# Row writes ahead of row fetches, and the load of the sorted expert sums moved to the last unit

**Trace summary.** How to read it: one execution, slowest core, us unless ns; L and a number is a source line. 1 busy time by engine, 2 the same in 40 slices (tenths; PEclk the granted TensorE clock), 3 DMA queues, 4 the chain that set the end, 5 groups by cost and what they waited for, 6 DMA issues and landing times.

```text
span 1373.0 us, 76894 instructions
## 1 busy us (share of the span) xinstructions
PE 1337.8 (97%) x35943; PEld 1165.6 (85%) x35943; DVE 449.9 (33%) x835; ACT 318.4 (23%) x530; POOL 42.1 (3%) x61
## 2 busy tenths in 40 slices
PE   8999999999999789999999999999999999998998
PEld 6888888888888689999988888988998888887876
DVE  7887555557886400200200200200210110021224
ACT  7565444446533300010010010010010010011112
POOL 1010000000000100000000000000000000000000
PEclk9999999999999999999999999999999999999999
DMA  8477555556423889999999999999999999999960
GB/s 317 178 248 248 187 188 191 193 176 242 158 89 136 338 302 412 421 400 422 422 406 421 423 402 422 422 397 417 422 405 422 422 411 405 421 422 419 422 284 31
DMA packets 75679, 448.46 MB, mean 327 GB/s; under 512 B 9580, under 2 KB 9580, under 8 KB 31984
## 3 DMA queue, kind: packets, MB, share of 16 engines
q1 hardware_dynamic: 70848, 435.19, 80.2%
q0 software_dynamic: 4640, 12.58, 2.7%
q10 hardware_dynamic: 144, 0.03, 0.0%
HBM read 442.48 MB, written 7.08 MB: 327 GB/s over the span
## 4 chain that ended last, share of the span: by engine, by line
PE 90%; DMA 8%; issue 1%; DVE 1%; ACT 0%; POOL 0%; SPq 0%; POOLq 0%; DVEq 0%; ACTq 0%
PE PS L984 35%; PE PS L551 10%; PE PS L553 10%; PE PS L552 10%; PE PS L1006 9%; PE PS L1015 7%; DMA raw<-in_e_w_down 5%; PE PS L1010 3%; DMA SC<-in_e_w_gu 2%; DMA SC<-in_e_w_down 1%; PE PS L602 1%; PE PS L846 0%; PE PS L692 0%; PE PS L620 0%; PE PS L956 0%
## 5 line engine op out<-in xcount | busy, mean ns | idle before, releaser
L984 PE MATMUL PS<-gain,raw 128*32 128x88 f32 x14464 | 290.8, 240 | 10.5 <-issue 7.6
L984 PEld LDWEIGHTS PS<-gain,SC 128*32 128x32 f32 x14208 | 285.6, 111 | 9.2 <-issue 2.9
L984 PEld LDWEIGHTS PS<-gain,raw 128*32 128x32 f32 x14464 | 281.7, 111 | 12.4 <-issue 8.3
L984 PE MATMUL PS<-gain,SC 128*32 128x88 f32 x14208 | 285.7, 240 | 3.3 <-issue 2.3
L551 PE MATMUL PS<-w_hi,xT_hi 128*128 128x512 f32 x536 | 212.9, 397 | 0.5 <-DVE w_lo L1519 0.5
L553 PE MATMUL PS<-w_lo,xT_hi 128*128 128x512 f32 x536 | 209.0, 390 | 0.0
L552 PE MATMUL PS<-w_hi,xT_lo 128*128 128x512 f32 x536 | 208.7, 389 | 0.0
L1411 ACT ACTIVATE junk<-PS 128x352 f32<-128x352 f32 x56 | 26.0, 464 | 750.1 <-PE PS L984 750.1
L2028 DVE TENSOR_TENSOR junk<-junk,PS 128x352 f32<-128x352 f32 x56 | 29.2, 521 | 513.8 <-ACT junk L1411 507.1
L1519 DVE TENSOR_TENSOR w_lo<-raw,w_hi 128x1024 fp32r<-128x1024 f32 x144 | 168.9, 1221 | 23.3 <-ACT w_hi L1117 21.6
L1015 PE MATMUL PS<-raw,he 128*32 128x256 f32 x660 | 154.7, 385 | 9.7 <-DMA raw<-in_e_w_down 9.7
(11 more groups left out here) (305 smaller groups left out, 975.3 us busy)
## 6 DMA issues: line engine op xcount, KB each, us to landing
raw<-in_e_w_gu SPq DMA_DIRECT2D x113, 1024.0 KB, 11.4
SC<-in_e_w_gu SPq DMA_DIRECT2D x111, 1024.0 KB, 11.6
SC<-in_e_w_down SPq DMA_DIRECT2D x57, 1024.0 KB, 11.6
raw<-in_e_w_down SPq DMA_DIRECT2D x55, 1024.0 KB, 11.7
raw<-in_ffn_w_gu SPq DMA_DIRECT2D x44, 512.0 KB, 4.7
raw<-in_w_in_c SPq DMA_DIRECT2D x32, 512.0 KB, 5.5
raw<-in_ffn_w_down SPq DMA_DIRECT2D x22, 512.0 KB, 5.0
raw<-in_w_in_ab SPq DMA_DIRECT2D x20, 512.0 KB, 7.1
```

Of the source, the lines that this page charges most:

```text
L984: m = pe.matmul(PS[32 * f:32 * (f + 1), side, b * SLOTS:b * SLOTS + CAP], paired[:, b // 2, b % 2, 32 * f:32 * (f + 1)], xe[:, k, :], star ...
```

**Timings so far.**

| what | before |
|---|---|
| median of the timed runs | 1377.65 us (1376.7 to 1378.02) |
| the profiled execution, its own time | 1374.81 us |
| span of the profile | 1373.0 us |
| TensorE matmul busy | 1337.8 us, 97% of the span |
| VectorE, ScalarE, GpSimd busy | 449.9, 318.4, 42.1 us |
| moved by DMA | 448.46 MB, mean 327 GB/s |
| share of DMA waits in the chain that ended last | 8% |
| granted TensorE clock, mean | 0.995 |

**Reference program.**

```python
def moe_swiglu(h, w_router, b_router, w_gu, w_down):
    logits = (h @ w_router).astype(jnp.float32) + b_router.astype(jnp.float32)
    top_logit, top_idx = lax.top_k(logits, TOP_K)
    top_w = jax.nn.softmax(top_logit, axis=-1)
    gates = jnp.sum(jax.nn.one_hot(top_idx, N_EXPERTS, dtype=jnp.float32) * top_w[..., None], axis=-2)
    gates = gates.astype(h.dtype)
    out = jnp.zeros_like(h)
    for e in range(N_EXPERTS):
        out = out + gates[..., e:e + 1] * swiglu(h, w_gu[e], w_down[e])
    return out
...
x = x + rms_norm(ffn, norm_g[layer, 3])
gate = jax.nn.sigmoid(x @ ple_w_gate[layer])
x = x + gate * (p[layer] @ ple_w_proj[layer])
```

**Patch.** On GpSimd the write of row block i now comes ahead of the fetch of rows, and the fetch also waits until two units of the item have gone through TensorE. The load of the sorted sums waits until the item's fifth gated product in the loop is done (one before the last). ScalarE scales the loaded sums, and VectorE adds them, after their work on the last gated product.

```diff
             def fetch_rows(i, first=False):
                 pool.wait_ge(src_ready, i + 1)
+                pool.wait_ge(used, i * (EU * 2 * RING) + (2 * (G_MOE + 4) + 2 * 2 * RING))
                 if first:
                     pool.wait_ge(gat_done, 4)
                 else:
...
+            write_rows(0)
             fetch_rows(0, True)
-            write_rows(0)
             pool.wait_ge(table_ready, 1)
             last_item = pool.value_load(itab[0:1, 0:1], min_val=E - 1, max_val=ITEMS - 1)
             with pool.Fori(1, last_item) as i:
+                write_rows(i)
                 fetch_rows(i)
-                write_rows(i)
             write_rows(last_item)
             pool.wait_ge(rows_written, last_item * 16 + 16)
             pool.wait_ge(rows_turned, last_item)
+            pool.wait_ge(used, last_item * (EU * 2 * RING) + (2 * (G_MOE + 4) + 4 * 2 * RING + 8))
             pool.sem_inc(y_seen, 1)
             pool.dma_start(acc, ybuf[0:SEQ, :].rearrange("(t p) n -> p t n", p=P)).then_inc(y_loaded, 16)
             pool.dma_start(xn[:, :, :], ybuf[SEQ:ROWS, :].rearrange("(t p) n -> p t n", p=P)).then_inc(y_loaded, 16)
...
                         if u == 0:
                             pT(2)
                         hi_last(u)
+                else:
+                    with act.Fori(0, EU - 2) as u:
+                        unit(u, False)
+                unit(EU - 2, None if last else True)
+                if last:
                     act.wait_ge(rank_ready, 1)
                     act.wait_ge(y_loaded, 32)
                     for t in range(T):
                         act.activation(acc[:, t, :], acc[:, t, :], ACT.Copy, scale=by_rank[:, 0, t:t + 1]).then_inc(acc_scaled, 1)
-                else:
-                    with act.Fori(0, EU - 2) as u:
-                        unit(u, False)
-                unit(EU - 2, None if last else True)
...
                         lo_last(u)
-                    add_rows()
                 else:
                     with dve.Fori(0, EU - 2) as u:
                         unit(u, False)
                     turn_xg(i + 1)
                 unit(EU - 2, None if last else True)
+                if last:
+                    add_rows()
```

**Predicted.** The weight stream was taken to bound the kernel, with TensorE equally full. Saving 5 us and losing 4 gave -1 us, so 1376.8 us, 8 in 10 between 1372.5 and 1380.0.

**After the run.** New time over old: 1.0020, so close to no change.

The change made the kernel slower: 1379.64 us median (1377.47 to 1382.31) against 1377.05 us (1374.82 to 1380.51), 20 runs each. The ratio is 1.0020 with a 95% interval of 1.0014 to 1.0026, so about 2.7 us, 1.9 to 3.6. The prediction had 1376.8 us and no change as its likeliest case; 1379.64 us lies inside its range of 1372.5 to 1380.0, but the kernel moved the other way.

What follows compares the result with a forecast made beforehand.

Steps and rivals of the forecast that it cites:

- its likeliest case: Whole kernel: within 0.2% of the time before, chance 0.47; faster by over 0.2% had 0.33, slower by over 0.2% 0.20.
- The step that failed: Row traffic of each item: fetch moved two units from the write makes two smaller disturbances, their sum expected to stay.
- the prediction's waits for weights: TensorE's waits for weights, said to add up to 9.7 us before down products and 2.8 us before gated ones.
- The sums: Last item: later loads save 5.0 us in its first units; 4 to 5 us return as waits near its end.
- the 1 us that was to be kept: Stretch behind the last weights, at 134 GB/s, where a late granule hurts less: about 1 us gained.
- The adding: Scaling and adding the sums should hide behind the last two down products.
- its strongest risk: Sums land after the last gated product; scaling and adding hold up copies out of PSUM: some 4 us more, 1381 us.

**Why the prediction was wrong.**

**The main cause.** The change delayed the row fetch in every item, the first one too. In the kernel before, the first fetch went out at 479.56 us, where the weight stream ran at 250 GB/s with the DMA engines 0.68 busy, and it was free: with this fetch left out altogether the kernel took 1376.35 us against 1376.78 (ratio 0.9996, 0.9987 to 1.0005). The change put it at 519.40 us into a full stream. Moving this one fetch alone, in the kernel before, made it 1380.01 us against 1376.78 (ratio 1.0021, 1.0009 to 1.0032), about 2.9 us and as much as the whole change lost (ratio 1.0020). With this fetch put back into the changed kernel, 1.0007 (0.9997 to 1.0017) was left. The traces of the eight kernels agree: from the second silu of the first item to the first silu of the fourth it took 299.06 to 300.68 us in the four with the first fetch early or left out, and 302.05 to 304.51 us in the four with it late, whatever was done with the later rows and the sums.

**The step that failed** is the one that the row traffic is only split into two smaller disturbances whose sum stays, because the stream has no reserve. Two things in it were wrong. The argument "the stream is full, so moved bytes cost the same" was read off stretches from 584 us on and carried to the whole stage; at the stage's start the stream wasn't full, and there one of the seven fetches had been free. The term was taken as 0 and measured 2.9 us. And nothing was split: in the full stream the row writes leave the rate at 420 to 424 GB/s over the 15 us behind them, and the fetch alone takes it down to 367 to 384, so the whole disturbance went where the fetch went. That the sum stays is nearly right for the later items. In the fourth to the seventh item, which work with no lead left, an item took 107.79 us on average before the change (796.17 to 1227.33 us) and 107.92 us after it (800.44 to 1232.10 us), both from first silu to first silu.

Two smaller slips didn't decide it: the prediction's waits for weights left out two of four lines (12.5 us in place of 14.6), and 1377.65 - 1 is 1376.65 and not 1376.8.

**Why the cost shows later than its cause.** Nothing waits around 519 us: TensorE is busy 15.00 of 15.00 us from 515 to 530 us, though the rate is down from 398 to 366 GB/s. The ring starts the stage with a lead, and the fetch spends part of it: the granules issued between 545 and 590 us landed 6.8 to 8.0 us after their issue (medians) in the four traces with the first fetch early or left out, and 9.0 to 10.8 us in the four with it late. With no reserve in the stream this isn't won back. With only this fetch moved, TensorE's waits from 600 to 720 us grew from 1.6 to 3.7 us, and a wait list of the stretch of the fetch itself would have shown nothing.

**The sums: mechanism right, size nearly.** The forecast was that loading the 2 MB later saves 5.0 us in the last item's first units, and that 4 us of it come back as waits at its end. In the traces 4.85 us were won up to the fifth gated product in the loop and 4.6 us were lost behind it: the last gated product and the down product behind it waited 0.66, 1.37, 1.15 and 1.36 us for weights. With the late load of the sums as the only change the kernel took 1376.01 us against 1376.37, a ratio of 1.0000 (0.9989 to 1.0010). Of the 1 us that was to be kept, 0.25 us is left in the two traces; the ratio's interval, from 1.5 us faster to 1.4 us slower, can't tell the two apart. "Trainium Kernel Development and Optimization" of the Trainium skill, section Key Constraints, says that DMAs issued from SyncE, ScalarE and GpSimd all run on the same 16 DMA engines and interleave, so that another queue saves issue time only. The trace agrees: the late loads on GpSimd's queue took 12.6 and 19.0 us to land, the weight granules around them in SyncE's queue up to 17.6 us (median of a group) where 11.7 was usual, and both together moved 418 GB/s.

**The adding.** The prediction let the late scaling and adding hide behind the last down products, and named as its strongest risk that they don't, for 4 us. They hid. ScalarE waited 1.25 us for the sums to land, scaled them by 1330.7 us, VectorE added them by 1332.2 us, and the copies out of PSUM came only at 1340.2 us. With a sixteenth of the sums loaded, and the adding as late, the time from the last gated product's silu to the copy ahead of the last down product was 5.54 us, as before the change (5.55), where the changed kernel took 6.96.

**What stays open.** By the run times, whether the six later fetches also lose something by being apart from their writes: the changed kernel with the first fetch put back was 1.4 us slower by the medians, with an interval from 0.4 us faster to 2.3 us slower. The traces say that they lose a little. In the fourth to the seventh item an item took 107.78 to 107.81 us in the four kernels with the later rows as before, and 107.88 to 108.06 us in the four with the new order. That is 0.07 to 0.28 us an item, or 0.4 to 1.7 us over six items (an estimate from these traces); why is not shown.

**What to carry to other kernels.**

Before moving a transfer that repeats in a loop, look at every place where it stands, the first iteration above all: a pipeline that is filling can have gaps in which a transfer is free, as here, and a rule made for the steady state takes it out of there. In a stream that is full and matched to its consumer, lost lead isn't won back, so look for its price in the next waits and not where it arose. Before pricing a pair of transfers as one, see which of them makes the dip. Moving a load within such a stream only moved the wait here; a transfer was free where the stream stood.

**What the runs showed of the hardware that had not been expected.**

The fetch of token rows takes more from a full weight stream than its bytes, and the write of rows, on the same GpSimd queue, does not. The first fetch brings 0.26 MB, which is 0.6 us at 422 GB/s, and moving it into the stream cost 2.9 us (1.2 to 4.4). Behind every fetch in the full stream the rate over 15 us fell to 367 to 384 GB/s in the trace after the change, and behind the writes it stayed at 420 to 424.

Two loads of 64 KB into 8 partitions, also on GpSimd's queue, 0.3 us by bytes, pulled six microseconds of stream down from 423 to 307 and 242 GB/s with the DMA engines reported 1.13 and 0.91 busy; by the missing bytes ((423 - 307) x 3 + (423 - 242) x 3 = 0.89 MB) that is 2.1 us.

Why so much is not shown here. "DMA: Bandwidth & Descriptors" of the Trainium skill, section SWDGE vs HWDGE vs iDMA, says that GpSimd's and SyncE's DMAs feed different queues inside each DMA engine, and that the engine goes round between them. This could let a short transfer hold up a weight granule, but no run here separates that, and since the writes leave the rate as it was, sharing the engines with GpSimd's queue can't be the whole reason.
